# Merge gates of a two-layer transformer kernel computed with seven block products instead of eight

## The chip, the cores and the metric

The kernel runs on one core of a Trainium2 chip. The time is the device time of one execution in microseconds (us). The engines of the core run side by side, each through its own instruction list in order, and wait for each other through semaphores: TensorE (PE, matrix products into the banks of PSUM), VectorE (DVE), ScalarE (ACT), GpSimd (POOL) and SyncE (SP, which here only issues DMAs).

## The reference

Two layers over 256 tokens of width 1024, everything in float32. Of each layer this matters here:

```python
h = rmsnorm(x, norm_attn[l]);  proj = h @ w_in[l]
... # three attention branches: out_a (NSA), out_b (MLA), out_c (FOX), each 256 x 512
gates = sigmoid(merge_logits + b_merge[l]).reshape(B, T, 3, D)     # merge_logits: 3072 columns of proj
mixed = gates[:, :, 0] * (out_a @ w_o_nsa[l]) + gates[:, :, 1] * (out_b @ w_o_mla[l]) \
      + gates[:, :, 2] * (out_c @ w_o_fox[l])
x = x + mixed @ w_out[l]
x = x + hier_moe(rmsnorm(x, norm_ffn[l]), ...)                      # 32 experts of 3 MB of weights each
```

## The kernel before

A layer is an attention part (`attention_sync`, `attention_tensor`, `attention_scalar`, ... one function per engine, lines 743 to 1497) and an expert part (`moe_*`). The order of all work is written out by hand; each function is one engine's list.

The attention part first projects `h` with `w_in` (line 856 makes transposed results, weights stationary and tokens moving; line 862 makes rows), then prepares MLA queries, keys and compressed keys, and then runs 16 units. A unit is one pair of heads of one of four attentions (FOX 0 to 3, MLA 4 to 7, SLC 8 to 11, WIN 12 to 15). In unit u TensorE runs in this order: `scores(u+1)` (line 1040), one merge gate, `turn(u)` (line 1051, six transposes of the probabilities), in every third unit another merge gate, and `values(u-1)` (lines 1065 and 1067). In between VectorE does `normed(u)` (lines 1449 to 1458), `shifted(u+1)` (line 1436: adds the bias, takes the maximum) and `unit_out(u-2)` (lines 1468, 1474), and ScalarE does `probabilities(u+1)` (line 1196, exponentials) and `turned(u)` (line 1213, copies of the transposes). The banks of the scores are single: `scores(u+2)` waits until `shifted(u+1)` is done.

The merge gates are 24 per layer, each 128 columns of the 3072 for all 256 tokens: `gate_logits(q)`, eight matmuls of 128x128 by 256 tokens (line 856), then one tanh on ScalarE (line 1205), with the bias as a column. They stand in the units as filler for TensorE. Two of them are placed ahead of unit 0.

After the units the merge (line 1099) multiplies the outputs of the three branches with `w_o`: 24 groups of four matmuls of 256 columns, each result 128 output columns by 256 tokens; VectorE multiplies with the gates and adds (lines 1490 to 1497) into `mixT`, the transposed result that the product with `w_out` (line 1587) needs as stationary operand. Then come residual, routing, gathering (line 1638) and the experts.

Weights stream through a ring of 20 slots of 1 MB, by DMAs that SyncE issues in a fixed order, each behind a wait for the last reader of its slot. `L_MG` is the first of 12 loads for gates, `L_WO` of 6 for `w_o`, `L_OUT` of 4 for `w_out`. From the last units on the expert weights are loaded too; the 21st expert load (number 21) waits in `moe_sync` for `s_xg`, which TensorE raises when the first gathering is done.

The lines that matter most:

```python
for u in range(UNITS):                       # attention_tensor, line 1076
    before, after = gates_at(u)
    if u + 1 < UNITS: scores(u + 1)
    gate_logits(before)
    turn(u)
    if after is not None: gate_logits(after)
    if u >= 1: values(u - 1)
values(UNITS - 1)
```

## Time and profile before

| | us |
|---|---|
| median of 3 runs | 1052.14 (1051.8 to 1052.58) |
| profiled execution | 1053.67 |
| its span | 1051.8 |
| TensorE busy in the span | 968.3 (92%) |
| VectorE, ScalarE, GpSimd busy | 280.5, 215.2, 25.3 |
| mean DMA rate | 278 GB/s (292 MB) |

The profile lists every float32 matmul as two records (384 for the 192 matmuls of the merge), every transpose as one. A record's mean time is a latency; back to back the records start closer together, which the busy time of a group divided by its count shows. Busy TensorE is modelled and pipelined, so that "no idle time" means that its queue always held work that could start. The expert part shows TensorE waiting for DMAs, the attention part does not.

### The profile page before, as it was taken

Reading aid. Unit: us, or ns where it says so; the run is one execution under the profiler, and the core shown is the slowest. Engines: PE = TensorE matmul, PEld = TensorE weight load, DVE = VectorE, ACT = ScalarE, POOL = GpSimd, SP = SyncE. Lnnn points to the kernel's source line nnn. Section 1 sums busy time; section 2 is a strip of 40 time slices with the busy share of each in tenths; the row PEclk is TensorE's granted clock in tenths of the full one; section 3 lists DMA queues with packets and bytes.
Section 4 is the critical chain, followed back from the end, with each engine's and each line's share of the span. In section 5 each row is a group of like instructions: output and inputs, shape, how many; then the busy total and the mean of one; then the engine's idle time right before and its main releaser. Section 6 shows DMA issues by size and latency. Waiting matters only on the chain. (4 is left out here: it accounts for less than half of the span.)

```text
span 1051.8 us, 14177 instructions
## 1 busy us (share of the span) xinstructions
PE 968.3 (92%) x5804; PEld 699.7 (67%) x5804; DVE 280.5 (27%) x961; ACT 215.2 (20%) x576; POOL 25.3 (2%) x72
## 2 busy tenths in 40 slices
PE   9999999999999996786899999999999999976675
PEld 8888788778887543333288887887888855522341
DVE  2321533442423111110130215344333331100112
ACT  1211354550012020000111015544400302000001
POOL 0000000000000000000010000000000000000000
PEclk9999999999999998888999999999999999988898
DMA  9956663528956999999997452543299489999995
GB/s 298 331 180 194 113 194 99 187 84 262 378 199 267 422 421 420 422 421 421 358 322 246 161 160 86 161 160 121 81 344 374 161 347 421 420 422 420 421 417 190
DMA packets 134871, 292.04 MB, mean 278 GB/s; under 512 B 13838, under 2 KB 101140, under 8 KB 113044
## 3 DMA queue, kind: packets, MB, share of 16 engines
q1 hardware_dynamic: 131440, 288.36, 74.2%
q10 hardware_dynamic: 3364, 2.74, 1.6%
q8 instruction: 47, 0.77, 0.3%
q14 instruction: 20, 0.16, 0.0%
HBM read 288.44 MB, written 2.64 MB: 277 GB/s over the span
## 5 line engine op out<-in xcount | busy, mean ns | idle before, releaser
L856 PE MATMUL bank<-tail,ring 128*128 128x256 f32 x1280 | 289.1, 382 | 0.0
L856 PEld LDWEIGHTS bank<-tail,ring 128*128 128x128 f32 x1280 | 239.2, 190 | 39.4 <-issue 8.7
L1667 PE MATMUL bank<-ring,tail 128*32 128x512 f32 x896 | 115.7, 675 | 53.0 <-DMA ring<-in_moe_w_up 49.0
L1667 PEld LDWEIGHTS bank<-ring,tail 128*32 128x32 f32 x896 | 32.8, 122 | 133.0 <-issue 133.0
L1099 PE MATMUL bank<-tail,ring 128*128 128x256 f32 x384 | 83.4, 380 | 0.0
L1099 PEld LDWEIGHTS bank<-tail,ring 128*128 128x128 f32 x384 | 72.8, 190 | 10.2 <-issue 0.3
L1946 DVE SCALAR_TENSOR_TENSOR tail<-tail,bank 128x256 f32<-128x256 f32 x16 | 6.7, 420 | 264.7 <-ACT tail L1802 264.7
L1196 ACT ACTIVATE ring<-ring,small 128x128 f32<-128x128 f32 (+1 forms) x128 | 56.6, 443 | 75.0 <-DVE small L1443 75.0
L1716 PE MATMUL bank<-ring,tail 128*32 128x512 f32 x480 | 58.6, 596 | 7.1 <-DMA ring<-in_moe_w_down 4.2
L1674 PE MATMUL bank<-tail 128*128 128x512 f32 x128 | 59.2, 605 | 0.0
L1587 PE MATMUL bank<-ring,tail 128*128 128x256 f32 x256 | 56.9, 380 | 0.0
L862 PE MATMUL bank<-ring,tail 128*128 128x256 f32 (+2 forms) x320 | 53.6, 327 | 0.0
L1638 PEld LDWEIGHTS bank<-tail 128*128 128x128 f32 x384 | 45.2, 196 | 11.3 <-issue 10.6
L1802 ACT ACTIVATE tail<-bank 128x256 f32<-128x256 f32 x16 | 6.1, 383 | 227.1 <-PE bank L1667 205.7
L1587 PEld LDWEIGHTS bank<-ring,tail 128*128 128x128 f32 x256 | 48.2, 190 | 6.3
L862 PEld LDWEIGHTS bank<-ring,tail 128*128 128x128 f32 x320 | 49.6, 191 | 3.5
L1638 PE MATMUL bank<-tail 128*128 128x128 f32 x384 | 47.9, 284 | 2.5 <-ACT tail L1785 2.0
L1674 PEld LDWEIGHTS bank<-tail 128*128 128x128 f32 x128 | 23.0, 189 | 36.4 <-issue 36.4
L1436 DVE CUSTOM_DVE_ANT_0 ring<-bank,ring 128x128 f32<-128x128 f32 x96 | 28.6, 354 | 50.4 <-PE bank L1040 50.1
L1716 PEld LDWEIGHTS bank<-ring,tail 128*32 128x32 f32 x480 | 14.6, 109 | 35.8 <-issue 24.3
L1040 PE MATMUL bank<-ring 64*128 64x128 f32 (+3 forms) x256 | 34.8, 347 | 0.0
L1458 DVE TENSOR_TENSOR ring<-ring,small 128x256 f32<-128x256 f32 x64 | 32.8, 554 | 1.1
(277 smaller groups left out, 837.5 us busy)
## 6 DMA issues: line engine op xcount, KB each, us to landing
ring<-in_moe_w_up SPq DMA_DIRECT2D x56, 1024.0 KB, 24.4
ring<-in_moe_w_gate SPq DMA_DIRECT2D x56, 1024.0 KB, 22.3
ring<-in_moe_w_down SPq DMA_DIRECT2D x52, 1024.0 KB, 16.1
ring<-in_w_in SPq DMA_DIRECT2D x48, 1024.0 KB, 7.8
ring<-in_moe_w_gate SPq DMA_DIRECT2D x16, 512.0 KB, 8.5
ring<-in_moe_w_up SPq DMA_DIRECT2D x16, 512.0 KB, 8.9
ring<-in_w_out SPq DMA_DIRECT2D x8, 1024.0 KB, 8.3
ring<-in_moe_w_down SPq DMA_DIRECT2D x16, 512.0 KB, 16.1
```

Source lines behind the costliest of these rows:

```text
L856: last = pe.matmul(dst, weight(k), hT[:, k, :], start=(k == 0), stop=(k == KD - 1))
L862: last = pe.matmul(dst, tokens[:, k, t * P:(t + 1) * P], weight(k), start=(k == 0), stop=(k == KD - 1))
L1040: last = pe.matmul(bank[half][:, lo:hi], q[:, t * P:(t + 1) * P], k[:, 0:hi - lo], start=True, stop=True)
L1099: last = pe.matmul(bank[q % 4][:, 0:T], wo[:, c, (m % 4) * P:(m % 4 + 1) * P], oT[:, b, c, :], start=(c == 0), stop=(c == 3))
L1196: last = act.activation(pr, pr, ACT.Exp, scale=scale, bias=mx[:, c:c + 1], accum_out=sm[:, c:c + 1])
L1436: last = dve.tensor_tensor_reduce(out=prob[u % 3][:, half, lo:hi], in0=bank[half][:, lo:hi], in1=b, scale=1.0, scalar=PAD, op0=ALU.add, op ...
L1458: last = dve.tensor_tensor(pr, pr, bc(factors(rs, u)[:, t, :], [P, 2, hi - lo]), ALU.mult)
L1587: last = pe.matmul(bank[4 + i][:, t * T:(t + 1) * T], mixT[:, k, t * P:(t + 1) * P], w[:, k, :], start=(k == 0), stop=(k == KD - 1))
L1638: last = pe.matmul(b[:, (k % 4) * P:(k % 4 + 1) * P], rows_k, Sel[:, g % 2, t, :], start=(t == 0 and k % 4 == 0), stop=(t == NT - 1), skip ...
L1667: last = pe.matmul(bank[4][CAP * e:CAP * e + CAP, :].rearrange("p (a f) -> p a f", a=2), XT[:, k, CAP * e:CAP * e + CAP], ring[:, lo:lo + ...
L1674: return pe.matmul(bank[2 * t + half][:, :], ST[:, t * P:(t + 1) * P], ysb[:, 512 * half:512 * half + 512], start=(g == 0), stop=(g == NGR ...
L1716: last = pe.matmul(bank[5 + n][CAP * e:CAP * e + CAP, :], hidden_rows(g)[:, a, CAP * e:CAP * e + CAP], moe_home(place(g, 8 + e))[:, a * D ...
```

## The change

Two gates of 256 columns each (a left and a right weight slot, `L_MG+2p` and `L_MG+2p+1`) are computed as a pair p = 0..5 by the seven-product scheme for a 2x2 block matrix product. The blocks of `h` are a11, a12 (tokens 0 to 127, first and second half of the 1024 inputs), a21, a22 (tokens 128 to 255); the blocks of the weights are the top and bottom halves of the two slots. Each product is four matmuls of 128 stationary token columns by 256 moving weight columns, so the gates now come out as rows (tokens on the partitions).

- GpSimd makes four sums of blocks of `h` once per layer (`hsum`), and for each pair the difference of the two halves of the bias.
- VectorE makes four differences of weight blocks per pair in the ring slots (128x1024 each, in place).
- ScalarE writes the bias (or the first product, for the common part) into a PSUM bank ahead of the products ("seeds"), which then accumulate on it; it copies three intermediate results per pair out of PSUM and makes four tanh.
- VectorE adds two of the copies to the common part, kinds 6 and 7.
- The products are spread over the units in a fixed order, two per unit and a third in every third unit; 42 per layer, four of them ahead of unit 0. `values` uses one bank instead of two.
- The merge makes rows: 12 groups of four matmuls of 512 columns. The mixed rows are then turned by 16 transposes per layer (`turn_mixed`) and copied to `mixT` by ScalarE, and the product with `w_out` for the first 128 tokens runs in two halves of the inputs, with the last four transposes between them.
- Both slots of a pair are reloaded when its last product (kind 4) is done. Six bias rows per layer are loaded by broadcasting DMAs, two issued by SyncE, four by ScalarE. Semaphores of the overflow path are used a second time for the new waits.

```diff
+    ORDER = [(1, 0), (5, 0), (2, 0), (3, 0)]
+    for p_ in range(1, PAIRS):
+        ORDER += [(1, p_), (6, p_ - 1), (5, p_), (2, p_), (7, p_ - 1), (3, p_), (4, p_ - 1)]
+    ORDER += [(6, PAIRS - 1), (7, PAIRS - 1), (4, PAIRS - 1)]
+    def pieces_at(u):
+        n = 4 + 2 * u + (u + 2) // 3
+        return ORDER[n:n + 2], ORDER[n + 2:n + 3] if u % 3 == 0 else []
...
+            def block_product(dst, tokens, weights):
+                for k in range(KD // 2):
+                    last = pe.matmul(dst, tokens[:, k, :], weights[:, k, :], start=False, stop=(k == KD // 2 - 1),
+                                     skip_group_check=True)
...
+            def gate_piece(kind, p):
+                if kind == 1:
+                    att_wait(pe, L_MG + 2 * p)
+                    pe.wait_ge(s_seed, seeded("left", p))
+                    block_product(psum_left, hT[:, 0:4, 0:P], left[:, 0:4]).then_inc(s_gp, 1)
...
+                elif kind == 7:
+                    pe.wait_ge(s_tp, difference(3, p))
+                    pe.wait_ge(s_u, 2 * p + 1)
+                    block_product(psum_common, hsum[:, 2], left[:, 0:4]).then_inc(s_gp, 1)
+                else:
+                    pe.wait_ge(s_tp, difference(4, p))
+                    pe.wait_ge(s_u, 2 * p + 2)
+                    block_product(psum_common, hT[:, 4:8, P:T], left[:, 4:8]).then_inc(s_gp, 1)
...
             def values(u):
-                if u >= 2:
-                    pe.wait_ge(s_oe, u - 1)
-                o = bank[6 + u % 2]
+                if u >= 1:
+                    pe.wait_ge(s_oe, u)
+                o = bank[6]
...
-            pe.wait_ge(s_gt, 24)
-            for q in range(24):
+            for j in range(2 * PAIRS):
+                p, t = divmod(j, 2)
+                if j == 2:
+                    pe.wait_ge(s_gt, 4 * PAIRS)
                 for c in range(4):
-                    last = pe.matmul(bank[q % 4][:, 0:T], wo[:, c, (m % 4) * P:(m % 4 + 1) * P],
-                                     oT[:, b, c, :], start=(c == 0), stop=(c == 3))
+                    last = pe.matmul(bank[j % 4][:, :], oT[:, b, c, t * P:(t + 1) * P], wo[:, c, :],
+                                     start=(c == 0), stop=(c == 3))
+                if j >= 2 * PAIRS - 3:
+                    turn_mixed(pe, j - 9)
...
+            def other_differences(p):                                   # VectorE, behind product 3
+                dve.wait_ge(s_gp, product(3, p))
+                dve.tensor_tensor(right_bottom, right_bottom, right_top, ALU.subtract).then_inc(s_tp, 1)
+                dve.wait_ge(s_tp, difference(2, p))
+                dve.tensor_tensor(left_top, right_bottom, left_top, ALU.subtract).then_inc(s_tp, 1)
+                dve.tensor_tensor(left_bottom, left_bottom, right_bottom, ALU.subtract).then_inc(s_tp, 1)
...
             shifted(0)
+            gate_sum(3, 0)
             for u in range(UNITS + 2):
                 normed(u); shifted(u + 1); unit_out(u - 2)
+                for kind, p in before + after:
+                    gate_sum(kind, p)
```

How the lists move, at three places. Numbers behind "bank" are PSUM banks, "landed" is a weight load, and the "overflow" names are the reused semaphores: `overflow_gate_tanh` a seed, `overflow_hidden` a copy by ScalarE, `overflow_gathered_taken` a weight difference, `overflow_hiddenT_taken` one of VectorE's two sums. First TensorE in unit 0, before:

```order
L1040 MATMUL bank1<-ring 128x256
L856 MATMUL bank2<-tail,ring 128x256 [waits gate_tanh,landed3]
L856 MATMUL bank2<-tail,ring 128x256 x7
L1051 MATMUL bank4<-cst,ring 128x128 [waits row_factors_ready]
```

and after the change, the same place:

```order
L1141 MATMUL bank1<-ring 128x256
L1072 MATMUL bank3<-ring,tail 128x256 [waits overflow_gate_tanh,landed4]
L1072 MATMUL bank3<-ring,tail 128x256 x3
L1072 MATMUL bank2<-ring,tail 128x256 [waits overflow_gate_tanh,overflow_gathered_taken]
L1072 MATMUL bank2<-ring,tail 128x256 x3
L1152 MATMUL bank4<-cst,ring 128x128 [waits row_factors_ready]
```

Eight matmuls into one bank have become two products of four matmuls into two banks, each behind waits of its own. Second, VectorE from the end of `shifted(0)` to the start of `shifted(1)`, after the change:

```order
L1632 TENSOR_SCALAR small<-small 128x4
L1669 TENSOR_TENSOR ring<-ring 128x1024
L1671 TENSOR_TENSOR ring<-ring 128x1024
L1672 TENSOR_TENSOR ring<-ring 128x1024
L1638 RECIPROCAL small<-small 128x4
L1647 TENSOR_TENSOR ring<-ring,small 128x2x128
L1647 TENSOR_TENSOR ring<-ring,small 128x2x256
L1625 ISA ring,small<-bank,ring 128x128
```

Before, the reciprocal of `normed(0)` (line 1449 there) stood directly behind line 1443, which is line 1632 here: three differences now stand between. The same three stand at the end of every third unit. Third, TensorE at the end of the last unit, after the change:

```order
L1072 MATMUL bank2<-ring,tail 128x256 [waits overflow_hiddenT_taken,overflow_gathered_taken]
L1072 MATMUL bank2<-ring,tail 128x256 x3
L1166 MATMUL bank6<-ring 64x256 [waits unit_out_ready,probsT_ready]
L1166 MATMUL bank6<-ring 64x256
L1168 MATMUL bank6<-ring 64x128 x2
L1166 MATMUL bank6<-ring 64x256 [waits unit_out_ready,probsT_ready]
L1166 MATMUL bank6<-ring 64x256
L1168 MATMUL bank6<-ring 64x128 x2
L1203 MATMUL bank0<-ring,tail 128x512 [waits unit_out_ready,landed6]
```

The last two `values` now go into one bank, so the second waits until VectorE has taken the first.

## Rows read from the trace of the kernel before

**Rows 1.** Page, part 2: DMA rate in 40 slices of 26.3 us.
```profile
GB/s 298 331 180 194 113 194 99 187 84 262 378 199 267 422 421 420 422 421 421 358 322 246 161 160 86 161 160 121 81 344 374 161 347 421 420 422 420 421 417 190
```

**Rows 2.** Windows: length, busy of PE, PEld, DVE, ACT, POOL; PE clock, DMA share, GB/s.
```profile
128.90:250.00 121.10, 121.10 (x716) 98.43 (x716) 47.27 (x209) 53.09 (x177) 0.79 (x1) 1.00 0.46 144
...
318.00:328.00 10.00, 8.77 (x61) 8.43 (x60) 4.23 (x20) 5.31 (x8) 0.74 (x2) 0.83 0.33 128
340.00:360.00 20.00, 19.70 (x129) 9.61 (x130) 3.45 (x9) 1.96 (x4) 0.76 (x2) 1.00 1.01 422
838.00:845.00 7.00, 5.76 (x50) 5.15 (x52) 4.08 (x19) 3.78 (x5) 0.23 (x1) 1.00 0.33 138
```

**Rows 3.** Groups of instructions by shape: busy us, mean ns, idle before.
```profile
L1667 PE MATMUL bank<-ring,tail 128*32 128x512 f32 x896 | 115.7, 675 | 53.0 <-DMA ring<-in_moe_w_up 49.0 <-issue 4.0
L1099 PE MATMUL bank<-tail,ring 128*128 128x256 f32 x384 | 83.4, 380 | 0.0
...
L1205 ACT ACTIVATE ring<-bank,small 128x256 f32<-128x256 f32 x48 | 22.4, 472 | 46.3 <-PE bank L856 46.3
```

**Rows 4.** Timeline of TensorE, units 11 and 12: start, length.
```profile
209.32 0.93 PE L1040 MATMUL bank<-ring 64*128 64x128 f32 x8
...
215.28 0.93 PE L1040 MATMUL bank<-ring 64*128 64x128 f32 x8
...
216.14 3.72 PE L856 MATMUL bank<-tail,ring 128*128 128x256 f32 x16
...
219.70 0.82 PE L1051 MATMUL bank<-cst,ring 128*128 128x128 f32 x6
...
220.35 3.62 PE L856 MATMUL bank<-tail,ring 128*128 128x256 f32 x16
...
223.90 0.65 PE L1065 MATMUL bank<-ring 128*64 128x256 f32 x4
...
224.70 0.93 PE L1040 MATMUL bank<-ring 64*128 64x128 f32 x8
```

**Rows 5.** Timeline, weight loads of two adjacent 512-column matmul records (PEld).
```profile
115.00 0.19 PEld L977 LDWEIGHTS bank<-ring 128*128 128x128 f32 x1 [0.24 <-issue]
...
115.43 0.19 PEld L977 LDWEIGHTS bank<-ring 128*128 128x128 f32 x1 [0.24 <-issue]
```

**Rows 6.** Timeline of TensorE, eight transposes between two groups of matmuls.
```profile
304.65 1.04 PE L1593 MATMUL bank<-cst,x_res 128*128 128x128 f32 x8
...
305.52 0.81 PE L1587 MATMUL bank<-ring,tail 128*128 128x256 f32 x3
```

**Rows 7.** Groups of instructions of VectorE by shape.
```profile
L1413 DVE TENSOR_TENSOR ring<-ring,cst 128x2048 f32<-128x2048 f32 x2 | 4.6, 2292 | 0.1
...
L1411 DVE TENSOR_TENSOR ring<-ring,cst 128x1024 f32<-128x1024 f32 x2 | 2.4, 1219 | 0.0
```

**Rows 8.** Timeline of VectorE and ScalarE in one unit.
```profile
210.29 0.29 DVE L1436 CUSTOM_DVE_ANT_0 ring<-bank,ring 128x128 f32<-128x128 f32 x1 [1.19 <-PE bank L1040]
...
211.61 0.41 DVE L1474 TENSOR_TENSOR tail<-tail,bank 128x256 f32<-128x256 f32 x1
...
213.01 0.49 ACT L1196 ACTIVATE ring<-ring,small 128x256 f32<-128x256 f32 x1
...
213.62 0.18 DVE L1449 RECIPROCAL small<-small 128x4 f32<-128x4 f32 x1 [1.60 <-ACT ring L1196]
...
214.03 1.03 DVE L1458 TENSOR_TENSOR ring<-ring,small 128x256 f32<-128x256 f32 x2
```

**Rows 9.** Timeline of SyncE, expert loads 20 and 21 in layer 0.
```profile
288.93 0.43 SPq L534 DMA_DIRECT2D tail<-in_moe_w_down  x1
...
328.49 0.33 SPq L534 DMA_DIRECT2D tail<-in_moe_w_down  x1
```

**Rows 10.** The same two loads in layer 1.
```profile
806.65 0.43 SPq L534 DMA_DIRECT2D tail<-in_moe_w_down  x1
...
844.59 0.33 SPq L534 DMA_DIRECT2D tail<-in_moe_w_down  x1
```

More of the change, by code:

```diff
@@ L234, in program, with gate @@
     hvr = region(24320, P)
-    def gate(q):
-        return region(21504 + T * q, T) if q < 12 else region(18432 + T * (q - 12), T)
+    gbias = [region(at, 2 * T) for at in (14592, 15104)]
+    right5 = [region(at, T) for at in (15616, 15872)]
+    right53 = region(16128, T)
+    left1 = region(16384, T)
+    def gate(p):
+        return region(21504 + 1024 * p, NT, 2 * T) if p < 3 else region(18432 + 1024 * (p - 3), NT, 2 * T)
     ohs = region(10752, OH_ALL)
@@ L761, in attention_sync @@
                     sp.wait_ge(s_mq, 4)
+                    for p in range(2):
+                        sp.dma_start(gbias[p], bias_row(layer, p)).then_inc(s_gb[p], 16)
                     sp.wait_ge(s_mk, 2)
                 elif m < L_WO:
-                    sp.wait_ge(s_mgl, 2 * (m - L_MG) + 2)
+                    sp.wait_ge(s_gp, product(4, (m - L_MG) // 2))
                 else:
-                    sp.wait_ge(s_mg, 4 * (m - L_WO) + 4)
+                    sp.wait_ge(s_mg, 2 * (m - L_WO) + 2)
                 attention_load(sp, layer, n)
@@ L818, in attention_sync, with turn_mixed @@
                 moe_load(sp, layer, c)
+        def turn_mixed(pe, i):
+            n, t = divmod(i, 2)
+            pe.wait_ge(s_mgd, 2 * PAIRS - 4 + i + 1)
+            for a in range(4):
+                last = pe.transpose(bank[i][:, a * P:(a + 1) * P],
+                                    mix[:, t, (4 * n + a) * P:(4 * n + a + 1) * P], ident)
+            last.then_inc(s_mxt, 1)
         def attention_gpsimd(pool):
@@ L975, in attention_tensor @@
             pe.wait_ge(s_kcT, 1)
+            pe.wait_ge(s_mqe, 3)
             for t in range(NT):
[L977 removed]
+                pe.matmul(bank[MV_BANK[t]][:, :], ckvT[:, t * P:(t + 1) * P], uv, start=True, stop=True)\
                   .then_inc(s_mv, 1)
@@ L1216, in attention_scalar @@
             probabilities(0)
-            for q in range(AHEAD):
-                gate_tanh(q)
+            gate_step(2, 0)
+            gate_step(3, 0)
             for u in range(UNITS):
-                before, after = gates_at(u)
+                before, after = pieces_at(u)
                 if u + 1 < UNITS:
                     probabilities(u + 1)
-                gate_tanh(before)
+                for kind, p in before:
+                    gate_step(kind, p)
                 turned(u)
-                if after is not None:
-                    gate_tanh(after)
+                for kind, p in after:
+                    gate_step(kind, p)
+            for i in range(4):
+                n, t = divmod(i, 2)
+                act.wait_ge(s_mxt, i + 1)
+                act.activation(mixT[:, 4 * n:4 * n + 4, t * P:(t + 1) * P],
+                               bank[i][:, :].rearrange("p (k c) -> p k c", k=4), ACT.Copy).then_inc(s_mxe, 1)
         def attention_vector(dve):
@@ L1575, in moe_tensor, with w_out @@
         def moe_tensor(pe):
-            def w_out(t, i):
+            def w_out(t, i, ks=range(KD)):
                 if t == 0:
@@ L1603, in moe_tensor @@
             for i in range(4):
-                w_out(0, i)
+                w_out(0, i, range(0, 4))
+                if i == 3:
+                    turn_mixed(pe, 3)
+            for i in range(4):
+                w_out(0, i, range(4, 8))
             w_out(1, 0)
```

301 lines of the change are left out of this document (218 added, 83 removed).

## The prediction

> **What bounds the kernel now.** I read the DMA rates of the page first: from about 340 to 520 us, and again at the end of layer 1, the rate stands at 420 to 422 GB/s [rows 1], and there TensorE waits for expert weights, 49.0 us over both layers [rows 3]. That part is bound by memory. The attention part is not: the window from 128.9 to 250 has TensorE busy for its whole length, VectorE for 47 of 121 us, ScalarE for 53, DMAs for 0.46 of the time [rows 2]. So the gates, although they are called filler, cost TensorE their full length.
>
> What an earlier end of the attention part is worth depends on the experts' DMAs. Load 21 is issued when the first gathering is done: 328.49 against load 20 at 288.93, and between 318 and 328 the DMAs stand at a share of 0.33 [rows 2, 9]. The saturated stream starts behind TensorE's list, not by itself, and its bytes stay the same. I expect the whole expert part to move forward with the attention part.
>
> **The gate products, per layer.** A unit with one gate takes 215.28 - 209.32 = 5.96 us, the one with two takes 224.70 - 215.28 = 9.42 [rows 4]. The difference, 3.46, is eight matmuls, 0.433 each. 24 gates x 8 = 192 matmuls become 42 x 4 = 168. 24 fewer by 0.433: -10.4 us. The stationary operand is now a block of tokens, but the shapes (128x128, 256 moving columns) are the same.
>
> **The merge, per layer.** 384 records took 83.4 us, 0.217 each [rows 3], 192 per layer: 41.7. It becomes 96 records of 512 columns; two such records start 0.43 apart [rows 5]: 41.3, so -0.4. VectorE's work per group (two operations) stays under the 3.4 us of a group. The 16 transposes are new on TensorE: eight took 305.52 - 304.65 = 0.87 [rows 6], so 0.109 each, +1.7. Each of the four groups of transposes waits for a merged row made one group of matmuls earlier (the last one for a row behind 16 matmuls of `w_out`), so I add no wait. The copies into `mixT` run on ScalarE, idle there.
>
> **Inside the units, in the steady state.** Three units take 5.96 + 5.96 + 9.42 = 21.34 before; with seven products of 4 x 0.433 = 1.73 in place of four gates, 19.6. Will VectorE keep up? From the start of scores, shifting starts at 0.97 and frees VectorE at about 2.7 (through line 1474: 211.61 + 0.41 - 209.32); `normed` takes 213.62 to 215.06, 1.4 [rows 4, 8]. That is about 3.3 per unit, 9.8 for three. New per pair: four differences of 1024 columns at 1.22 [rows 7] and two sums at 0.42: 5.7. Together 15.5 of 19.6 us, so it fits in the mean. The tight spot is the unit with product 3: its three differences start about 3.5 us after its scores and end 3.7 later, at 7.2, while the unit lasts 5.96; `normed` of the next unit ends at 8.6, but `turn` comes 4.3 into the next unit, at 10.3. Margin 1.7. The next `shifted` ends near 10.1, and the next scores after it are wanted at 5.96 + 7.7 = 13.7. Margin 3.6. ScalarE gets ten operations of some 0.45 [rows 3] per pair instead of four, 2.7 us more in 19.6; its load in the units was 53 of 121. Each product depends on a copy, seed or sum made a unit earlier. Cost of the steady state: 0; from below, no gain is left to find there since TensorE has no idle time; from above, a seam per extra bank change. A seam shows as 3.56 for a gate between other work (219.70 - 216.14) against 3.46 in the difference: 0.1. 42 - 24 = 18 extra seams make at most +1.8 per layer.
>
> **At the start of the units.** `gate_sum(3, 0)` puts three differences (3.7) ahead of `normed(0)` (1.3, FOX). They start when product 3 is done, which is when scores(1) start. Then `turn(0)` is possible at 5.1, TensorE reaches it after scores (0.86) and two products (3.5), at 4.4: a pause of 0.7. ScalarE's seed and copy for the first pieces are late too (tanh, seed, seed, copy, seed at 0.45 behind the exponentials): 0.3 more. +1.0 per layer, bounds 0.5 and 2. The two first differences ahead of unit 0 lie where VectorE waits for TensorE, and I cost them at nothing; uncovered they would be 2.4.
>
> **At the end of the units.** Unit 15 has no scores and all of products 6, 7 and 4 of the last pair. Product 7 waits for VectorE's sum behind product 6, and that sum stands behind the three differences (to about 6.5 after scores(15) started), `normed(15)` (1.4), `unit_out(13)` and itself (0.4 each): about 8.9. TensorE is ready at 5.96 + 1.73 = 7.7: a pause of 1.2. Then the last two `values` share a bank: the copy of 0.42 between them and two signals, 0.65. +1.85 per layer, bounds 0.6 (the sharing alone) and 4.
>
> **Other edits.** The block sums on GpSimd, the bias rows and the changed setup lie beside projection matmuls with TensorE busy: 0. The weights of pairs 4 and 5 are fetched later than before (behind product 4 of pair 0, in unit 2, wanted in unit 7, about 30 us): 0. Loads of `w_o` and `w_out` are wanted in the merge, over 25 us behind their issue: 0. SyncE's list passes two bias loads before the wait for the latent keys: 0.
>
> **Sum.** Per layer -10.4 - 0.4 + 1.7 + 1.0 + 1.85 = -6.2; twice -12.4. The profiled execution took 1053.67 (span 1051.8): 1041.3. It stands 1.5 above the median of the runs, so the forecast is 1039.8, rounded 1040. Without any pause it is -9.1 per layer, 1034. With seams and pauses at their upper bounds it is -10.4 - 0.4 + 1.7 + 1.8 + 2 + 4 = -1.3 per layer, 1049.5; between the ends I take the small values since every wait but those two was found covered by more than a microsecond.
>
> **Rivals.** (a) The pauses cost clock. Before, the clock was at its upper level of 2.4 GHz through the units (1.00); in 318 to 328, with TensorE paused for 1.23 us, it was granted 0.83, so part of that stretch ran at 1.2 GHz; around the same pause in layer 1 (838 to 845, 1.24 us) it stayed at 1.00 [rows 2]. The stretch between the two loads took 39.56 us in layer 0 and 37.94 in layer 1 [rows 9, 10], so a fall costs 1.6. Four new pauses, each with a fall: +6.4, 1046. For it: it happened at once in two such pauses. Against: the new pauses are shorter. The Trainium skill, "TensorE: Matmul & The Clock Gate", section "A second HAM failure mode: psum-queue depth-cycling", says that short idles between groups of matmuls that change banks can be enough for the clock to swing between its two levels. The changed units alternate between three banks with a wait at each, which is that pattern; the kernel before alternated between two with the clock at 1.00, so the trace does not bear the rule out.
>
> (b) The expert part does not move: if the experts' stream were bound by when its first loads start, the gain would be taken back as longer DMA waits, and the time stays at 1052. For it speak the 422 GB/s [rows 2]; against it, that load 21 follows TensorE [rows 9].
>
> (c) Slower: VectorE falls behind. It decides where a difference takes more than 1.8 us, since three of them may then use up the margin of 1.7. At the 2.29 of the row twice as wide [rows 7] they end 3.2 later; `turn` pauses 1.5 in each of four such units, and start and end pauses grow by 3.2 each: +12.4 per layer on -6.2, so +12.4 in all, 1064. For it: in-place operations on slots that TensorE reads are not in the trace. Against: 1.22 is measured for the same width with both operands in SBUF.
>
> **How the numbers follow.** Forecast 1040 with its own range of 1033 (no pause, and one fall of the clock avoided) to 1045: 0.70. (a) 1046: 0.12. (b) or anything else that eats the gain, 1052: 0.08. (c) or another late wait on the path: 0.10. What a measurement can tell from no change is about 0.2%, 1050.0 to 1054.2. Faster 0.81, same 0.09, slower 0.10. The range reaches over (a) and stops short of (b): 1033 to 1047.5.
>
> **What would show it.** The gates' 768 records of line 856 become 672 of their own line; the cycle of three units falls from 21.3 to about 19.6; TensorE waits near 0.7 us for VectorE's `normed` (line 1647 of the changed kernel) ahead of `turn(0)`, near 1.2 for line 1684 or 1688 in unit 15; load 21 is issued about 6 us earlier in layer 0 and 12 in layer 1; the differences take 1.2 each; the clock stays at 1.00 in the units. I am wrong if the cycle of three units is above 20, if VectorE waits disappear altogether (it became the bound), or if the idle time behind `in_moe_w_up` grows by what the attention part gained.

## The result, and the profile of the changed kernel

The change made the kernel slower. The median is 1061.14 us (1059.62 to 1062.59, 4 runs) against 1051.97 of the kernel before in the same session (1051.13 to 1052.58, 4 runs); the ratio is 1.0077, 95% interval 1.0063 to 1.0092. The profiled execution took 1062.59, its span 1060.7. The forecast was 1040.0 with 1033 to 1047.5.

I read the waits of TensorE first, between 90 and 330 us, the attention part of layer 0 (engine, tile and line, what it waited for: us in total, times, longest):

```profile
PE bank L1072 <- ACT bank L1287: 16.9, 1, 16.9
PE bank L1072 <- DVE ring L1684: 0.7, 1, 0.7
PE bank L1166 <- DVE tail L1663: 0.6, 1, 0.6
PE bank L1152 <- DVE ring L1647: 0.4, 1, 0.4
```

One wait of 16.9 us stands beside three small ones. The three are the pauses that the prediction had worked out, each smaller than forecast; the large one isn't in it. In layer 1 the large wait is absent, and ScalarE's seed is waited for once at the start of the units, behind the scores of unit 1, for 1.06 us:

```profile
661.36 3.69 PE L1072 MATMUL bank<-ring,tail 128*128 128x256 f32 x16 [1.06 <-ACT bank L1287]
```

L1072 is the block product, L1287 ScalarE's copy of the bias row into the bank in which the product accumulates (the seed). The rows around it (start, us, engine, line, operation, count, idle time before and its releaser):

```profile
114.10 6.31 SPq L803 DMA_DIRECT2D ring<-in_b_merge  x2
...
137.59 0.39 ACT L1287 ACTIVATE bank<-ring 128x256 f32<-128x256 f32 x1 [19.07 <-DMA ring<-in_b_merge]
137.64 1.41 POOL L904 TENSOR_TENSOR ring<-ring 128x256 f32<-128x256 f32 x2 [97.40 <-DMA ring<-in_b_merge]
...
138.12 6.14 PE L1072 MATMUL bank<-ring,tail 128*128 128x256 f32 x16 [16.92 <-ACT bank L1287]
```

SyncE issued the loads of the first two bias rows at 114.10 to 120.4. ScalarE's seed waited 19.07 us for them, GpSimd's difference of the two rows (L904) as well, and TensorE's first products began at 138.12. In layer 1 the same lines read:

```profile
643.52 1.69 SPq L803 DMA_DIRECT2D ring<-in_b_merge  x2
...
647.09 1.39 POOL L904 TENSOR_TENSOR ring<-ring 128x256 f32<-128x256 f32 x1 [81.96 <-DMA ring<-in_b_merge]
```

There the rows were used 3.6 us behind their issue; in layer 0 23.5 us. What was different on the DMA engines shows between 110 and 120 us, in this stretch's own DMA view (40 slices of 0.25 us; then packets, MB and share of the 16 engines for each queue; q10 is ScalarE's, q1 SyncE's):

```profile
DMA  9778999999999744444469686444544454444444
GB/s 98 90 102 168 227 233 242 242 248 246 242 246 246 156 61 49 49 49 49 49 102 221 106 197 139 66 49 49 55 49 49 49 55 49 49 49 49 49 49 49
...
q10 hardware_dynamic: 326, 0.50, 45.6%
q1 hardware_dynamic: 592, 0.66, 21.6%
...
ring<-in_b_merge SPq DMA_DIRECT2D x2, 256.0 KB, 23.6
```

ScalarE's queue carries nothing there but `bias_table<-tail`, the store of the bias table, 1.5 MB, issued at 102.05 in layer 0 only. It takes 45.6% of the engines' time and moves 0.50 MB in 10 us. In the slices where nothing else moves, the rate is 49 GB/s at a share of 0.45 (read at 117.2 to 118.2). The store was in the kernel before too, issued at 100.98.

The clock by stages (us, busy time of each engine, granted clock, DMA share, GB/s), which answers to [rows 2]:

```profile
110.00:120.00 10.00, 10.00 (x48) 6.91 (x47) 7.46 (x20) 3.45 (x6) 0.00 (x0) 1.00 0.67 116
120.00:128.90 8.90, 1.20 (x12) 0.95 (x9) 0.82 (x2) 0.00 (x0) 0.00 (x0) 0.84 0.74 143
128.90:140.00 11.10, 1.88 (x5) 1.55 (x6) 0.78 (x4) 1.99 (x6) 1.41 (x2) 0.50 0.51 126
140.00:160.00 20.00, 19.63 (x102) 15.10 (x101) 14.37 (x43) 10.13 (x36) 1.45 (x2) 0.92 0.10 29
```

The pause took the clock from 1.00 to 0.50, its lower level for the whole stretch 128.9 to 140. The first 16 records behind it took 6.14 us; 16 such records at the upper level take 3.72 (the row at 210.95, below). So the pause cost 16.9 us, and the lower clock behind it 2.4.

Inside the units the kernel ran as forecast. TensorE's products in three units, answering to [rows 4]:

```profile
204.98 3.72 PE L1072 MATMUL bank<-ring,tail 128*128 128x256 f32 x16
...
210.95 3.72 PE L1072 MATMUL bank<-ring,tail 128*128 128x256 f32 x16
...
215.16 1.89 PE L1072 MATMUL bank<-ring,tail 128*128 128x256 f32 x8
...
218.64 3.72 PE L1072 MATMUL bank<-ring,tail 128*128 128x256 f32 x16
...
224.60 1.56 PE L1072 MATMUL bank<-ring,tail 128*128 128x256 f32 x6
```

A unit has two products between its scores and its transposes (16 records), every third unit one more behind them (8, at 215.16). Three units last from 204.98 to 224.60, 19.6 us, where it was 21.34. The groups of the page that are new, answering to [rows 3] and [rows 7]:

```profile
L1072 PE MATMUL bank<-ring,tail 128*128 128x256 f32 x672 | 158.7, 388 | 19.4 <-ACT bank L1287 18.0 <-DVE ring L1684 1.4
...
L1203 PE MATMUL bank<-ring,tail 128*128 128x512 f32 x192 | 83.6, 593 | 0.0
...
L1671 DVE TENSOR_TENSOR ring<-ring 128x1024 f32<-128x1024 f32 x12 | 14.7, 1225 | 0.4
```

672 records of products, 192 of the merge in 83.6 us (384 in 83.4 before), and a difference takes 1.22 us.

Set side by side, layer 0 goes like this: scores of unit 1 start at 149.56 instead of 128.89, +20.7: 16.9 + 2.4 for the pause and its clock, 1.1 that had come up before it, in the setup (28 transposes there took 6.0 us instead of 5.1, and the first `w_in` load was waited for 1.6 instead of 1.2), and 0.3 that I can't place. The units then take 109.2 us instead of 117.0 up to the first product of the merge, -7.7. Load 21 of the experts is issued at 341.32 instead of 328.49 [rows 9], and layer 1 starts 12.8 later: the expert part moved as a whole. In layer 1 the units take 109.7 instead of 116.95 between the same two places (659.38 to 769.04, before 646.61 to 763.56), -7.3, and load 21 is issued at 853.11 instead of 844.59 [rows 10].

### The profile page after: what moved, and what is told of

Its sections match the earlier page's. It is cut to its first block and busy times, and to the rows that moved or that the text cites. A ratio compares the mean times of both kernels' runs of the same rounds, so it can differ in the third digit from the quotient of the medians.

```text
span 1060.7 us, 13923 instructions
## 1 busy us (share of the span) xinstructions
PE 953.3 (90%) x5548; PEld 650.1 (61%) x5548; DVE 343.0 (32%) x992; ACT 234.8 (22%) x656; POOL 45.7 (4%) x92
## 5 line engine op out<-in xcount | busy, mean ns | idle before, releaser
L1072 PE MATMUL bank<-ring,tail 128*128 128x256 f32 x672 | 158.7, 388 | 19.4 <-ACT bank L1287 18.0
L1896 PE MATMUL bank<-ring,tail 128*32 128x512 f32 x896 | 113.2, 663 | 55.7 <-DMA ring<-in_moe_w_up 51.7
L1072 PEld LDWEIGHTS bank<-ring,tail 128*128 128x128 f32 x672 | 126.0, 192 | 45.0 <-issue 28.7
L927 PE MATMUL bank<-tail,ring 128*128 128x256 f32 x512 | 112.8, 380 | 0.0
L927 PEld LDWEIGHTS bank<-tail,ring 128*128 128x128 f32 x512 | 96.5, 190 | 13.2 <-issue 0.4
L1203 PE MATMUL bank<-ring,tail 128*128 128x512 f32 x192 | 83.6, 593 | 0.0
L1945 PE MATMUL bank<-ring,tail 128*32 128x512 f32 x480 | 58.6, 596 | 7.7 <-DMA ring<-in_moe_w_down 4.7
L1203 PEld LDWEIGHTS bank<-ring,tail 128*128 128x128 f32 x192 | 36.0, 190 | 43.4 <-issue 43.4
L1811 PE MATMUL bank<-ring,tail 128*128 128x256 f32 x256 | 57.2, 380 | 0.0
L933 PEld LDWEIGHTS bank<-ring,tail 128*128 128x128 f32 x320 | 49.6, 191 | 3.5
L1811 PEld LDWEIGHTS bank<-ring,tail 128*128 128x128 f32 x256 | 47.9, 190 | 6.1
```

Of the source, the lines that this page charges most:

```text
L927: last = pe.matmul(dst, weight(k), hT[:, k, :], start=(k == 0), stop=(k == KD - 1))
L933: last = pe.matmul(dst, tokens[:, k, t * P:(t + 1) * P], weight(k), start=(k == 0), stop=(k == KD - 1))
L1072: last = pe.matmul(dst, tokens[:, k, :], weights[:, k, :], start=False, stop=(k == KD // 2 - 1), skip_group_check=True)
L1203: last = pe.matmul(bank[j % 4][:, :], oT[:, b, c, t * P:(t + 1) * P], wo[:, c, :], start=(c == 0), stop=(c == 3))
L1811: last = pe.matmul(bank[4 + i][:, t * T:(t + 1) * T], mixT[:, k, t * P:(t + 1) * P], w[:, k, :], start=(k == 0), stop=(k == KD - 1))
L1896: last = pe.matmul(bank[4][CAP * e:CAP * e + CAP, :].rearrange("p (a f) -> p a f", a=2), XT[:, k, CAP * e:CAP * e + CAP], ring[:, lo:lo + ...
```

## The experiments

Ratios are to the kernel before, run on the same chip in the same session. Its median was 1052.0 in the first session (11 runs) and 1053.55 in the second (18 runs), so kernels of different sessions are compared by ratio.

### The bias rows loaded early

```diff
+def bias_at(p):                      # rows 0 and 1: where the heads' outputs are kept later
+    return kept(5120 + 512 * p, 2 * T) if p < 2 else gbias[p % 2]
 # SyncE
-    for p in range(2):               # behind the queries
-        sp.dma_start(gbias[p], bias_row(layer, p)).then_inc(s_gb[p], 16)
+    if n == RING + L_KS:             # among the first projection weights
+        for p in range(2):
+            sp.dma_start(bias_at(p), bias_row(layer, p)).then_inc(s_gb[p], 16)
```

> The first two bias rows of a layer go to a place of their own (where the heads' outputs are kept later) and SyncE issues them near 55 us, among the early weight loads, instead of at 114.10 behind the queries. Theory A (in layer 0 the two rows land 23 us after their issue because ScalarE's store of the bias table occupies the DMA engines, and TensorE's first group of gate matmuls waits 16.9 us for ScalarE's seed out of them): the wait is gone, the clock that fell to 0.50 behind it stays up, layer 0's scores(1) come near 130 instead of 149.6, the time is about 1041.5 (1061.1 less 17.1 and 2.5), 1039 to 1044. Theory B (the rows are late for another reason, TensorE being late anyway for what ends beside it: the shorter list of gates can't start before the constants and sums of GpSimd): the wait passes to GpSimd's sums or VectorE's differences, and the time stays above 1055.

Measured: 1041.41 (1040.7 to 1043.89, 5 runs), ratio 0.990 (0.9881 to 0.9918). SyncE issued the two loads at 54.11. TensorE's waits of the same stretch:

```profile
PE bank L1078 <- DVE ring L1690: 0.7, 1, 0.7
PE bank L1172 <- DVE tail L1669: 0.6, 1, 0.6
...
PE bank L1158 <- DVE ring L1653: 0.2, 1, 0.2
```

The wait for the seed is gone and none took its place; scores of unit 1 start at 129.28, and the clock stays at 1.00 between 128.9 and 140:

```profile
128.90:140.00 11.10, 10.77 (x60) 8.15 (x59) 8.80 (x28) 5.63 (x22) 0.73 (x1) 1.00 0.56 139
140.00:160.00 20.00, 20.00 (x121) 16.37 (x120) 13.47 (x44) 11.28 (x40) 1.34 (x2) 1.00 0.54 172
```

Theory A held, with the number expected. Theory B falls. This alone doesn't tell why the rows were late: the new place also takes them past the weight loads that stand ahead of them in SyncE's list. The next run does.

### Only the store of the bias table moved

```diff
 # ScalarE, behind the setup of the rotation tables (about 41 us)
+    act.wait_ge(u_cp, 1)
+    act.dma_start(table, tabs.unsqueeze(1).broadcast_to([H, P, OH_W])).then_inc(u_tb, 16)
 ...                                  # behind take(11, ...), about 102 us
-    if layer == 0:
-        act.wait_ge(u_cp, 1)
-        act.dma_start(table, tabs.unsqueeze(1).broadcast_to([H, P, OH_W])).then_inc(u_tb, 16)
```

> Only the store of the bias table (1.5 MB, layer 0 only) moves, from about 102 us to about 50 us in ScalarE's list; the bias rows are issued where they were, near 114. Theory A (the store delays the rows): the rows land about 4 us after their issue as in layer 1 (3.5), the first seed is made by 120, and the time is about 1041.5, perhaps 2 more if the store now delays the loads of the projections. Theory C (the rows wait in SyncE's own queue behind 1 MB weight loads issued just ahead of them, which took 16 to 20 us there): the landing stays about 20 us late, the wait of L1072 for L1287 stays near 16, and the time stays near 1061.

Measured: 1042.92 (1040.87 to 1045.48, 6 runs), ratio 0.991 (0.9892 to 0.9928). The bias rows are issued where the changed kernel issues them, behind the same weight loads:

```profile
113.86 0.82 SPq L803 DMA_DIRECT2D ring<-in_b_merge  x2
...
117.25 3.25 POOL L904 TENSOR_TENSOR ring<-ring 128x256 f32<-128x256 f32 x2 [77.24 <-DMA ring<-in_b_merge]
```

GpSimd uses the first 3.4 us behind its issue instead of 23.5. The same weight loads stand ahead of the rows, so it was the store, and not SyncE's list by itself: theory C falls. Whether the store holds up the rows directly, or through the `w_in` loads ahead of them in the same queue, which it slows too, the runs don't separate. The store has its price at the new place as well: the five `w_in` loads that SyncE issues near 41 now take it 33.1 us to issue, where they took 9.3 in the kernel with the rows early (then two bias-row loads stood a little behind them). No one waited for them.

### A quarter of the store, and a filler out of 128 partitions

```diff
 # ScalarE, about 40 us: a filler of the table's size out of all partitions
+    act.dma_start(table.rearrange("h p w -> p h w"),
+                  cst[:, 0:OH_W].unsqueeze(1).broadcast_to([P, H, OH_W])).then_inc(u_tb, 16)
 ...
-    act.dma_start(table, tabs.unsqueeze(1).broadcast_to([H, P, OH_W])).then_inc(u_tb, 16)
+    act.dma_start(table[0:2], tabs[0:2].unsqueeze(1).broadcast_to([2, P, OH_W])).then_inc(u_tb, 16)
```

> The changed kernel, with a filler store of the same 1.5 MB out of all 128 partitions near 50 us, and at the place of the bias table's store (near 102) only a quarter of it, 0.375 MB for 2 of the 8 heads; the other heads' biases are not the reference's. Theory A: at the 49 GB/s that the store's queue showed, a quarter lasts 8 us, to about 111, so the rows issued at 114 land about 4 us later and the wait of 16.9 goes; the time is about 1041 to 1044. Theory C (the rows wait behind weight loads in SyncE's queue): nothing changes but the store's end, the wait stays near 16, 1061. The filler also shows what the store costs by itself: with 128 source partitions it should end within about 10 us where 8 partitions took some 30; if the number of source partitions doesn't matter, it takes as long.

Measured: 2084.52 in a single run. That time can't be used: with other biases the tokens are spread differently over the experts, and the trace is full of the path for experts that get more tokens than their buffer holds (L2290 to L2318), which no other kernel here enters. The stretch ahead of it, the attention part of layer 0, can be read:

```profile
PE bank L1072 <- ACT bank L1290: 2.6, 1, 2.6
```

2.6 us instead of 16.9. The filler, in the stretch 40 to 46:

```profile
GB/s 290 304 294 275 316 285 440 329 362 345 340 379 365 382 345 387 355 384 384 386 420 389 399 382 427 355 375 341 299 314 271 297 343 299 261 234 227 323 306 405
...
q10 hardware_dynamic: 1003, 1.52, 75.0%
```

The same 1.5 MB into the same tensor, 1.52 MB in at most 6 us, at least 253 GB/s. Out of 8 partitions, in the kernel with the store moved, the queue moved 0.29 MB in the 6 us from 58 to 64:

```profile
q10 hardware_dynamic: 190, 0.29, 41.7%
```

That is 48 GB/s at a share of 41.7%: over a third of the engines' time for a fifth of the rate. (In its busiest 2 us, 42 to 44, the filler moved 0.73 MB, 365 GB/s.) The wait of 2.6 that is left, where the sizes had let me expect none, is in line with the smaller store: out of only two partitions it was slower still, about 0.18 MB in the 6 us from 104 to 110 and not yet done at 116. The filler differs from the store in its order as well as in its source, so this run alone doesn't say what makes the store slow.

### Fillers out of other partitions

Three kernels with the bias rows early, each with one filler of the same 1.5 MB near 41 us and the real store where it was. The sources:

```diff
+    cst[0:8, 0:OH_W].unsqueeze(1).broadcast_to([H, P, OH_W])            # first kernel
+    cst[0:32:4, 0:OH_W].unsqueeze(1).broadcast_to([H, P, OH_W])         # second
+    cst[0:64, 0:OH_W].unsqueeze(1).broadcast_to([64, 16, OH_W])         # third
```

> The kernel with the rows early, and a filler store of the table's size near 40 us out of partitions 0 to 7 (constants, sent 128 times each); the real store stays where it was. It has the source and the order of the real store, without its data. All theories: about 49 GB/s as the real store, some 32 us long, and a share of about half the engines; the time is 1041 to 1045, since the early loads that it delays were hidden when the real store stood there (1042.9).

> The same filler out of 8 partitions that lie apart: 0, 4, 8 to 28. Theory F (the rate is limited by where in SBUF the source rows lie: rows side by side share a way out of it): the rate rises well over 49 GB/s, to 100 or more. Theory G (the rate is limited by the number of DMA engines, about half of the 16 as the share of 0.45 shows, or by the packets of 1536 bytes): it stays at 49. The Trainium skill, SBUF — State Buffer, section Door 1: The DMA port swizzle, says that partitions in groups of four reach different ports, at 27.2 GB/s each: by it, as an estimate, 8 ports would give 218 here and 2 ports 54 in the run beside it.

> The same filler out of partitions 0 to 63, each sent 16 times. Theory F (where the source rows lie decides; 64 partitions in a row reach no more ways out than 8 apart in steps of four): about the rate of the run with 8 apart, 100 to 220 GB/s, though all 16 engines take part and the share goes up to 0.9. Theory G (number of engines decides): twice the rate of the run with 8 apart, or as the filler out of 128 partitions, over 250 GB/s.

Measured: 1042.26, 1042.39 and 1042.25, one run each, which doesn't separate them (the kernel before took 1055.44 beside them). ScalarE's queue in the 4 us from 48 to 52 (packets, MB, share), out of partitions 0 to 7:

```profile
q10 hardware_dynamic: 127, 0.20, 42.9%
```

out of partitions 0, 4 to 28:

```profile
q10 hardware_dynamic: 312, 0.48, 31.7%
```

out of partitions 0 to 63, in the 2 us from 48 to 50 alone, since this filler ends near 52 (in the 4 us it moved 0.91 MB):

```profile
q10 hardware_dynamic: 310, 0.48, 63.0%
```

These are 50, 120 and 240 GB/s. Moving the 8 source rows apart, with nothing else changed, makes the filler 2.4 times as fast and lowers its share of the engines: theory F holds for the store as it is. 64 partitions give twice the rate of 8 apart at twice the share, which is what theory G said of this step and above the range of theory F. What else the engines carry doesn't explain the 120: between 52 and 56, where the whole rate falls from some 400 to 200 GB/s, the filler out of 8 apart moves 0.48 MB as before:

```profile
q10 hardware_dynamic: 311, 0.48, 31.6%
```

So with the rows apart the rate went with the number of engines that take part, 8 or 16 by the shares, at some 15 GB/s each. Why 16 engines reached 240 out of 64 partitions and 365 out of 128 isn't shown; beside the 240 the engines were full (the two queues have 63.0 and 44.4% of their time), beside the 365 the other queue had 8.7%.

The Trainium skill, "SBUF — State Buffer", section "Door 1: The DMA port swizzle", puts four neighbouring partitions on one port of 27.2 GB/s, so 54 for partitions 0 to 7 as an estimate: the 50 agrees. Its 218 for 8 ports, the expectation's estimate for 8 partitions apart, does not come out: 120 there, and 240 out of partitions 0 to 63. The measurements decide; the ports explain the first step and not the other two. The Trainium skill's "DMA: Bandwidth & Descriptors", section "Why a DMA increments its semaphore by 16 and not by 1", says that a DMA is spread over as many engines, up to 16, as divide its outermost dimension, 8 for the table; the share of 0.42 to 0.46, and of 0.32 with the rows apart, never above a half, agrees.

### The store moved in the kernel before

The same edit as above, made in the kernel before.

> The kernel before, with the store of the bias table moved early in ScalarE's list (from about 101 to about 41 us), as in the changed kernel that it repaired. Theory A (the store delayed SyncE's loads in the kernel before as well, 16 to 27 us for those issued near it, but nothing waited for them: a hidden cost that the change laid open): no change, 1052, within 0.2%, or 1 to 1.5 slower as the early store now holds up SyncE's early weight loads. Rival (the store cost the kernel before something too): 1045 to 1050.

Measured: 1053.95 (1051.9 to 1055.5, 12 runs), ratio 1.0006 (0.9994 to 1.0017): no difference. The store had cost the kernel before nothing that the times can tell (0.2%), since no one waited for what it delayed. The change put the first consumer near its end.

### One block product made twice

```diff
 elif kind == 3:
     pe.wait_ge(s_cp, 3 * p + 2)
+    for k in range(4):
+        pe.matmul(bank[7][:, T:2 * T], hsum[:, 3, k, :], right[:, 4 + k, :], start=(k == 0),
+                  stop=(k == 3), skip_group_check=True)
     block_product(psum_right, hsum[:, 3], right[:, 4:8]).then_inc(s_gp, 1)
```

> As the kernel with the rows loaded early, and TensorE makes one block product of each pair twice, the first time into half a bank that nothing reads: 24 matmuls more in a layer, which is what the change had removed. It uses the same operands and adds no wait. Theory A (the time of the units is that of TensorE's matmuls, 0.433 each): +10.4 per layer, 20.8 in all, near 1062, less up to 1.5 where the added matmuls lie in front of VectorE's late operations. Rival (the removal of 24 matmuls was worth less than its full length since VectorE, at 22 of 30 us busy, partly sets the pace now): the added matmuls fill time that is idle anyway, under +15, below 1056.

Measured: 1062.2 (1060.23 to 1066.13, 6 runs), ratio 1.0093 (1.0073 to 1.0113). Against the ratio 0.990 of the kernel it is built on that is 0.0193, or 20.3 us (some 3 either way by the two intervals); the profiled spans are 20.4 apart, 1060.0 and 1039.6. Theory A had 20.8. The gates of this kernel don't have the reference's values, since the added group begins in the bank whose other half holds the products (the last section says more). In the trace it has a group of its own:

```profile
L1099 PE MATMUL bank<-ring,tail 128*128 128x256 f32 x96 | 23.5, 388 | 0.0
```

96 records are 48 matmuls. TensorE's waits are those of the kernel without them, within 0.2 us each. So a matmul of the units is worth its full 0.43 us, put back here, and taken out in the cycle of three units, which is 4 matmuls and 1.7 us shorter than before.

### VectorE's differences made longer

```diff
 # in both kernels, ahead of the difference left_top; in the second, ahead of all four
+    s(dve.tensor_tensor(left_top, left_top, left_top, ALU.max))
+    s.sync()
     dve.tensor_tensor(left_top, right_bottom, left_top, ALU.subtract).then_inc(s_tp, 1)
```

> As the kernel with the rows loaded early, and one of the three differences that VectorE makes in a row has an equally long in-place operation ahead of it: +1.22 us per pair. With all four doubled the burst of three grew by 3.7, and TensorE's pauses for VectorE grew by about 17 per layer, five of them near 2.2 ahead of the transposes: a margin of about 1.5. Theory A (a margin of about 1.5 in the steady state, so 1.22 is hidden there, and only the pauses at the start and at the end grow by up to 1.2 each): +1 to +2.4 per layer, 1043.5 to 1046.5, clock at 1.00 in the units. Rival (no real margin: VectorE's slack was used up by latency that the sums don't show, and each of the five units pays 1.22 at once): +8 per layer, near 1057.

Measured: 1049.3 (1046.68 to 1051.08, 7 runs), ratio 0.9956 (0.9941 to 0.9972), 5.9 us above the ratio of the kernel with the rows early. Above the range of theory A, below the rival.

```profile
PE bank L1078 <- DVE ring L1692: 2.0, 1, 2.0
PE bank L1158 <- DVE ring L1653: 1.5, 1, 1.5
```

The steady state hides the 1.22 us, as A has it: L1158, the transposes ahead of the values, waits once, at the start, and not five times. The pauses at the start and at the end grew by 1.3 each, 2.6 per layer and 5.2 in both, where the expectation had 4.8 at most: they make up nearly all of the 5.9. In the profiled run, the longest of the seven (1051.08, its span 9.5 above that with the rows early), the rest goes with the clock, which the expectation had at 1.00:

```profile
740.00:760.00 20.00, 17.42 (x82) 12.48 (x81) 9.11 (x21) 5.78 (x18) 0.00 (x0) 0.91 0.52 180
```

The end pause of 1.97 us in layer 1 lies in this stretch; between 820 and 840, at the first gathering, the clock is 0.91 too. The kernel with the rows early has 1.00 in both. In layer 0 the same pause left the clock at 1.00 up to 300. Mean clock 0.961 against 0.966; the two shortest of the seven runs, both 1046.7, had a mean of 0.966 and 0.968, so the clock's part in the time differs from run to run.

> As the kernel with the rows loaded early, and each difference of two weight blocks on VectorE has an equally long in-place operation ahead of it (the maximum of a block with itself, which changes nothing): 2.44 instead of 1.22 us per difference, about 4.9 us more VectorE work per pair. Theory A (VectorE is beside TensorE in the steady state with margins of 1.7 us for turn and 3.6 for the next shifted): three differences end 3.7 later, turn pauses about 2 in each of four such units, the pauses at the start and the end grow by 3.7 each: about +15 per layer, near 1070 in all, 1062 to 1078. Theory D (the margin is much larger than worked out, since the differences may slip into the next unit): only start and end pauses grow, +7 per layer, near 1056. Theory E (VectorE is hardly on the path at all): below 1048.

Measured: 1091.9 (1088.74 to 1092.07, 4 runs), ratio 1.0366 (1.0343 to 1.0388): above every theory.

```profile
PE bank L1158 <- DVE ring L1655: 11.1, 5, 3.3
PE bank L1078 <- DVE ring L1697: 4.4, 1, 4.4
PE bank L1078 <- ACT bank L1293: 1.2, 1, 1.2
```

The waits themselves come out near theory A. Of the five at L1158 the first, 3.3, is the start of the units; the other four are between 1.2 and 2.5, together 7.8, where it had four of 2. With the start and the end it is 18.5 us, 17 more than in the kernel without doubling; 33 more in both layers. The span grew by 50.6, though. The rest goes with the clock:

```profile
140.00:160.00 20.00, 19.93 (x104) 15.83 (x105) 13.94 (x43) 11.25 (x40) 0.72 (x1) 0.85 0.20 53
220.00:240.00 20.00, 17.50 (x95) 13.69 (x94) 15.89 (x47) 8.87 (x34) 0.00 (x0) 0.91 0.31 106
```

0.85 and 0.91 where the kernel with the rows early has 1.00. As an estimate, one minus the mean clock times the span is the time lost to it: 0.049 x 1090.2 = 53 us here, 0.034 x 1039.6 = 35 there, so 18 more. It is an upper bound, since it counts stretches in which TensorE waits as well. 33 + 18 = 51.

### The last values in another bank

```diff
 # TensorE, values(u), and VectorE, unit_out(u)
-    if u >= 1: pe.wait_ge(s_oe, u)
-    o = bank[6]
+    if u == UNITS - 1: pe.wait_ge(s_cp, 3 * PAIRS)
+    elif u >= 1: pe.wait_ge(s_oe, u)
+    o = bank[7 if u == UNITS - 1 else 6]
```

> As the kernel with the rows loaded early, and the last unit's values go to bank 7 (free there, since the pair's right products have been copied out) instead of bank 6, which TensorE had to wait for VectorE to empty (0.6 us in each layer). Theory A (the pause is on the path to the end in both layers): 1.2 us less than the kernel with the rows early, about 1040.2. Rival: the merge's first group waits for the same copy anyway (it needs the last outputs), so the 0.6 only moves there: 1041.4.

Measured: 1039.97 (1037.94 to 1044.82, 6 runs), ratio 0.9885 (0.9865 to 0.9905). It includes the early bias rows. TensorE's waits in the attention part of layer 0:

```profile
PE bank L1078 <- DVE ring L1692: 0.7, 1, 0.7
...
PE bank L1158 <- DVE ring L1655: 0.2, 1, 0.2
```

The wait of L1172 is gone and didn't come back in the merge. The interval overlaps that of 0.990, so the 1.4 us between the medians is not resolved by the times; the trace shows the two waits of 0.6, one in each layer, gone. It has the lowest median here, and is faster than both kernels.

## Why the prediction was wrong

**The step that failed** is a term in the part on other edits: the bias rows at 0, in its first sentence because they "lie beside projection matmuls with TensorE busy", and again in its last, SyncE's two bias loads at 0. They had been costed as work and not as loads with a consumer: I noted that SyncE's list passes two bias loads and did not ask when they are due nor what else the DMA engines do then. ScalarE came to the seed at 118.5, 4.4 us behind their issue, TensorE had done its other work at 121.2, and the seed could be made only at 137.59. The cost was 16.9 us of pause and 2.4 of clock, against a forecast gain of 12.4. Taking their cause away in two independent ways gave 1041.4 and 1042.9, inside the range.

I could have read it in the trace of the kernel before. Its three `w_in` loads issued between 100 and 116 us, behind the store, have a median of 24.9 us from issue to landing; those issued between 85 and 100 have 5.5. The issues of the two stretches:

```profile
ring<-in_w_in SPq DMA_DIRECT2D x2, 1024.0 KB, 5.5
```

and from 100 to 116:

```profile
ring<-in_w_in SPq DMA_DIRECT2D x3, 1024.0 KB, 24.9
bias_table<-tail ACTq DMA_DIRECT2D x1, 1536.0 KB
```

They cost nothing there, and I passed over them for this reason.

**The gate products, -10.4 per layer**: right. One product of each pair made twice gave back 20.3 for 20.8.

**The merge, -0.4, and the transposes, +1.7**: 1.3 forecast. In the kernel with the rows early the advance on the kernel before shrinks from 14.16 us at the first product of the merge of layer 1 (749.4 against 763.56) to 12.65 at load 21 (831.94 against 844.59): 1.5.

**Start of the units, 1.0**: 0.4 in layer 0 of the changed kernel and 1.1 in layer 1, there for ScalarE's seed and not for `normed`; 0.2 in both layers with the rows early. **End, 1.2 and 0.65**: 0.7 and 0.6. In layer 0 these were too large by 1.2 together, with the rows early by 1.4. **Steady state, 0**: the units gained 7.7 in layer 0, where 10.4 less the measured pauses 1.7 would be 8.7. The 1.0 between is within the 1.8 that I had put as the bound for seams; I took 0. The two errors cancel, which is luck: 7.55 forecast, 7.7 measured.

**The expert part moves with the attention part**: right, in both directions. The loss of 12.8 in layer 0 arrived whole at the start of layer 1. Most of the gain of the kernel with the rows early did: load 21 of layer 0 is issued 7.4 earlier (321.05 against 328.49), layer 1 starts 6.4 earlier (521.84 against 528.26), and its span is 12.2 shorter than that of the kernel before, forecast 12.4. That this comes so close is partly luck. Load 21 of layer 0 was forecast 6 earlier; the kernel before had the clock at 0.83 ahead of it, which the prediction prices at 1.6, the repaired kernel has 1.00, and 1.0 was lost again on the way to layer 1.

**Rival (a), the clock**: the new pauses of up to 0.7 us cost none, nor does that of 1.06 (1.00 from 655 to 680), and neither do the changes of bank in the units (1.00 from 120 to 340 us and from 600 to 880 with the rows early), so the pattern that the prediction weighed, changes of bank with a wait at each, brought no fall here. Longer ones cost it in some cases: 0.91 around one of 1.97, and 0.50 behind that of 16.9. The stretch of the first gathering went the other way: 0.83 in layer 0 before, 1.00 in 320 to 340 in the changed kernel; but 0.87 in layer 1 (840 to 853), where it had been 1.00.

**Rival (b)**: did not happen. **Rival (c), VectorE late**: not at 1.22 us. Its margin of 1.7 for the transposes was right in the mean: 1.22 more is hidden in the steady state, 3.7 more shows as 1.2 to 2.5, in the mean 2.0, which leaves a margin of 1.7. Its price was too low: I left the clock out of it.

The rival that I lacked is a load that becomes due before what is under way beside it lets it land. With the 24.9 us above, the rows issued at 114 land at 139; TensorE has nothing else to do from 121 on, so 1040 and 18 is 1058, before any price for the clock.

## What to carry to other kernels

Where a change gives a load a new consumer, read when the load is issued and what other loads issued then take to land, the hidden ones above all: a slow transfer that nobody waits for is a trap for the next edit. Store out of partitions that lie apart, or many, when a small tile is copied many times. And give a pause that a change adds a price for the clock behind it: here from nothing (all up to 1.1 us in the units, and one of 2.0 in layer 0) over the 1.6 that the prediction read around 1.23 us at a gathering to 2.4 us behind the one of 16.9.

## What the runs showed of the hardware

- A store of 1.5 MB out of partitions 0 to 7, each row sent 128 times, moves 49 GB/s while it takes 42 to 46% of the DMA engines' time, and a load of another queue that is issued beside it landed 23.5 us after its issue instead of 3.5. Out of 8 partitions four apart it moves 120 GB/s, out of 64 240 (0.48 MB from 48 to 50), each time some 15 GB/s for each engine that takes part; out of 128 it moved 365 in its busiest 2 us.
- The store holds up the issue as well: SyncE needed 32.7 us to issue five loads beside the filler out of 0 to 7, 15.6 beside that out of 8 apart, 13.0 beside that out of 64, and 9.3 with no filler.
- GpSimd and VectorE slow each other where both read two operands from SBUF. GpSimd's difference of two bias halves (L904) takes 0.73 us alone (at 145.31 in layer 0) and 1.90 in layer 1, beside an operation of VectorE's with two SBUF operands, 2048 wide:

```profile
654.73 2.29 DVE L1602 TENSOR_TENSOR ring<-ring,cst 128x2048 f32<-128x2048 f32 x1
...
655.70 1.90 POOL L904 TENSOR_TENSOR ring<-ring 128x256 f32<-128x256 f32 x1 [4.76 <-DMA ring<-in_b_merge]
```

  The Trainium skill, "SBUF — State Buffer", section "SBUF: two separate sides", says that the two engines lock a shared pair of ports for a whole instruction where VectorE has two SBUF inputs; the row agrees: the difference ends 0.58 us behind VectorE's operation, near its own 0.73. The other way round, two of VectorE's weight differences take 2.88 us beside the first of GpSimd's in layer 1, and 2.35 in layer 0:

```profile
646.67 2.88 DVE L1567 TENSOR_TENSOR ring<-ring 128x1024 f32<-128x1024 f32 x2
```

  This and a second such place (L1580, 0.84 us instead of 0.42) put VectorE 0.95 us later, measured against the scores of unit 1, than in the kernel with the rows early, where GpSimd makes these differences long before (at 570.4). ScalarE's seed is as much later, and TensorE pauses 1.06 us at 661.36, where the other kernel has no such pause.
- Beginning an accumulation in one half of a bank disturbs products that accumulate in the other half: the doubled product changed the gates. The Trainium skill, "PSUM — Partial Sum Buffer", section "The four PSUM rules", states it: the first matmul of a group clears the marks of the whole bank, and the next product there overwrites instead of adding. The run shows the changed gates, not the step in between.
